# Row sums of a state-space stage broadcast by TensorE into PSUM instead of through DRAM and GpSimd

## What was changed

Each head's row of running sums is now broadcast to 128 partitions by a matmul of the sums with one column of the identity, into two PSUM banks taken from the tiles (which keep three of five). VectorE, not GpSimd, subtracts the column sums from it and writes `eb`. The factor dt moves from the turned x to the decays, where a scalar_tensor_tensor per head and part multiplies by dt and C.B; turning x becomes a plain copy on ScalarE. The exponential and the decays stand one unit later in the schedule than before, at two units and one unit ahead of y, with the new rows step at three. The round trip through DRAM goes.

```diff
     for j, n in enumerate(Y_AT):
-        place(n - 3, "exp", j)
-        place(n - 2, "decays", j)
+        place(n - 3, "rows", j)
+        place(n - 2, "exp", j)
+        place(n - 1, "decays", j)
         place(n, "y", j)
...
-    bx, by, bt, bst = c.pool(range(0, 5)), c.pool([5]), c.pool([6]), c.pool([7])
+    bx, brow, by, bt, bst = c.pool(range(0, 3)), c.pool(range(3, 5)), c.pool([5]), c.pool([6]), c.pool([7])
...
-        e.wait_ge(*v.at("cmT"))
-        e.dma_start(sums, cmT[:, :]).then_inc(*sums_landed.up("sums"))
-        e.wait_ge(*sums_landed.at("sums"))
-        for j in range(2):
-            row_load(e, j)
-        for j in range(2):
-            row_below(e, j)
-        for j in range(8):
-            if j < 6:
-                row_load(e, j + 2)
-                row_below(e, j + 2)
-            for i in (2 * j, 2 * j + 1):
-                e.wait_ge(*a.at(("z", i)))
-                e.wait_ge(*v.at(("y", i)))
-                e.tensor_tensor(zs(i), zs(i), xT[:, i, :], ALU.mult).then_inc(*g.up(("yz", i)))
+        for i in range(16):
+            e.wait_ge(*a.at(("z", i)))
+            e.wait_ge(*v.at(("y", i)))
+            e.tensor_tensor(zs(i), zs(i), xT[:, i, :], ALU.mult).then_inc(*g.up(("yz", i)))
...
@@ part_tensor @@
+        if what == "rows":
+            for p in range(2):
+                ps = brow.take(("ssm_row", i, p))
+                e.wait_ge(*ps.was)
+                for q in range(2):
+                    hd = 4 * i + 2 * p + q
+                    m = e.matmul(ps.t[:, q * 256:(q + 1) * 256], K["ident"][0:32, hd:hd + 1].to_broadcast([32, 128]), cmT[:, :])
+                m.then_inc(*t.up(("row", i, p)))
         if what == "y":
...
-            e.wait_ge(*v.at(("xt", 2 * i + 1)))
+            e.wait_ge(*a.at(("xt", 2 * i + 1)))
+            e.wait_ge(*v.at(("decays", i)))
...
-                e.wait_ge(*v.at(("decays", i, k // 2)))
...
@@ part_scalar @@
+        if what == "turn":
+            ps = c.psum.of(("ssm_xt", i))
+            e.wait_ge(*t.at(("xt", i)))
+            e.activation(xt[:, i, :, :], ps.t[:, 0:256].rearrange("p (h n) -> p h n", h=2), AF.Copy).then_inc(*a.up(("xt", i)))
+            c.psum.leave(("ssm_xt", i), a)
         if what == "exp":
...
-            e.wait_ge(*g.at(("rows", i)))
+            e.wait_ge(*v.at(("rows", i)))
...
@@ part_vector @@
-        if what == "turn":
...
-            e.tensor_tensor(xt[:, i, :, :].rearrange("p h (a d) -> p h a d", d=64), ps.t[:, 0:256].rearrange("p (h a d) -> p h a d", h=2, d=64),
-                            bc(dtc[:, :, 2 * i:2 * i + 2], 3, 64), ALU.mult).then_inc(*v.up(("xt", i)))
+        if what == "rows":
+            E = EB[i % 2]
+            e.wait_ge(*v.at("cols"))
+            if i > 1:
+                e.wait_ge(*t.at(("y", i - 2)))
+            for k, hd in heads(i):
+                ps = c.psum.of(("ssm_row", i, k // 2))
+                r = ps.t[:, k % 2 * 256:k % 2 * 256 + 256]
+                e.wait_ge(*t.at(("row", i, k // 2)))
+                e.tensor_scalar(E[:, k, 0:256], r, cmc[:, 0, hd:hd + 1], ALU.subtract, 0.0, ALU.min).then_inc(*v.up())
+                e.tensor_scalar(E[:, k, 256:384], r[:, 128:256], cmc[:, 1, hd:hd + 1], ALU.subtract, 0.0, ALU.min).then_inc(*v.up(("rows", i)))
+                if k % 2:
+                    c.psum.leave(("ssm_row", i, k // 2), v)
         if what == "decays":
...
-            for q in range(2):
-                x = E[:, 2 * q:2 * q + 2, :]
-                e.tensor_tensor(x, x, bc(CB[:, i // 2, :], 1, 2), ALU.mult).then_inc(*v.up(("decays", i, q)))
+            for k, hd in heads(i):
+                for part, cs in ((0, slice(0, 256)), (1, slice(256, 384))):
+                    e.scalar_tensor_tensor(E[:, k, cs], E[:, k, cs], dtc[:, part, hd:hd + 1], CB[:, hd // 8, cs], ALU.mult, ALU.mult).then_inc(*v.up(("decays", i)))
```

More of the change, by code:

```diff
@@ L2062, in mamba @@
     landed = c.event_signal("ssm_consts_landed", 16)
-    sums = c.nc.dram_tensor("ssm_sums", (32, T), F32).ap()
-    sums_landed, row_landed = c.event_signal("ssm_sums_landed", 16), [c.event_signal(f"ssm_row{i}_landed", 16) for i in range(2)]
-    bx, by, bt, bst = c.pool(range(0, 5)), c.pool([5]), c.pool([6]), c.pool([7])
+    bx, brow, by, bt, bst = c.pool(range(0, 3)), c.pool(range(3, 5)), c.pool([5]), c.pool([6]), c.pool([7])
     def sync(e):
@@ L2086, in gpsimd @@
         e.dma_start(drow[:, :], io["ssm_d"][0].partition_broadcast(128)).then_inc(*landed.up("consts"))
-        e.wait_ge(*v.at("cmT"))
-        e.dma_start(sums, cmT[:, :]).then_inc(*sums_landed.up("sums"))
-        e.wait_ge(*sums_landed.at("sums"))
-        for j in range(2):
-            row_load(e, j)
-        for j in range(2):
-            row_below(e, j)
-        for j in range(8):
-            if j < 6:
-                row_load(e, j + 2)
-                row_below(e, j + 2)
-            for i in (2 * j, 2 * j + 1):
-                e.wait_ge(*a.at(("z", i)))
-                e.wait_ge(*v.at(("y", i)))
-                e.tensor_tensor(zs(i), zs(i), xT[:, i, :], ALU.mult).then_inc(*g.up(("yz", i)))
-        S.g.mark("end")
[L2104 to L2119, removed]
+        for i in range(16):
+            e.wait_ge(*a.at(("z", i)))
+            e.wait_ge(*v.at(("y", i)))
+            e.tensor_tensor(zs(i), zs(i), xT[:, i, :], ALU.mult).then_inc(*g.up(("yz", i)))
+        S.g.mark("end")
     def tile_tensor(e, n):
@@ L2271, in part_vector @@
             c.psum.leave(("ssm_CB", i), v)
-        if what == "turn":
-            ps = c.psum.of(("ssm_xt", i))
+        if what == "rows":
+            E = EB[i % 2]
             e.wait_ge(*v.at("cols"))
-            e.wait_ge(*t.at(("xt", i)))
-            e.tensor_tensor(xt[:, i, :, :].rearrange("p h (a d) -> p h a d", d=64), ps.t[:, 0:256].rearrange("p (h a d) -> p h a d", h=2, d=64),
-                            bc(dtc[:, :, 2 * i:2 * i + 2], 3, 64), ALU.mult).then_inc(*v.up(("xt", i)))
-            c.psum.leave(("ssm_xt", i), v)
+            if i > 1:
[8 more added lines that the diff above has]
+                    c.psum.leave(("ssm_row", i, k // 2), v)
         if what == "decays":
```

## The computation

```python
z, xbc, dt = split_cols(h @ w_in, SSM_SPLITS)
xbc = conv(xbc, conv_w) + conv_b                 # causal, 4 taps
xbc = jax.nn.silu(xbc)
xs_, Bm, Cm = split_cols(xbc, (D_INNER, G * N, G * N))
dt = jax.nn.softplus(dt + dt_bias)
A = -jnp.exp(a_log)
a = dt * A                                       # per token and head, 32 heads
cum = jnp.cumsum(a)
y[l] = sum_{s <= l} (C[l] . B[s]) * exp(cum[l] - cum[s]) * dt[s] * x[s]
y = (y + d_skip * x) * silu(z)
out = rmsnorm(y) @ w_out
```

## Where the time went without the edit

| | |
|---|---|
| median of 3 runs | 2607.0 us (2605.1 to 2608.95) |
| profiled execution, its own time | 2608.95 us |
| its span | 2607.2 us |
| share of the span: PE, DVE, ACT, POOL | 92%, 75%, 55%, 12% |
| mean granted TensorE clock | 0.953 of full speed |
| chain that ended last, by engine | PE 78%, DVE 9%, ACT 4%, DMA 3%, POOL 3% |

### Its profile

The page is one execution under the profiler, slowest core; times in us unless marked ns, Lnnn a source line. Parts: engine busy times, 40 slices in busy tenths (PEclk is TensorE's granted clock), DMA queues, the critical chain, the costliest instruction groups (busy, mean ns, idle before and its releaser), DMA issues.

```text
span 2607.2 us, 32717 instructions
## 1 busy us (share of the span) xinstructions
PE 2400.3 (92%) x13786; PEld 2088.9 (80%) x13786; DVE 1958.6 (75%) x2112; ACT 1426.4 (55%) x1578; POOL 300.0 (12%) x338
## 2 busy tenths in 40 slices
PE   4877799897889999999999999998998998997998
PEld 3756699697778888888888888887887997886997
DVE  6756777686558898989898889886666775666675
ACT  3311444466647676767676777774444653434562
POOL 1101011037300000000000000001401110321110
PEclk9986899999979999999999999998998999998999
DMA  9662578543449999999999999985224554213551
GB/s 315 215 210 89 196 272 287 200 166 120 168 159 333 352 355 337 369 337 368 340 369 337 360 348 352 355 322 179 76 95 154 178 194 146 98 65 129 194 188 71
DMA packets 264740, 612.64 MB, mean 235 GB/s; under 512 B 18616, under 2 KB 33226, under 8 KB 264586
## 3 DMA queue, kind: packets, MB, share of 16 engines
q1 hardware_dynamic: 247808, 554.39, 59.0%
q0 software_dynamic: 15824, 55.72, 6.3%
q10 hardware_dynamic: 954, 0.37, 0.1%
HBM read 609.37 MB, written 1.08 MB: 234 GB/s over the span
## 4 chain that ended last, share of the span: by engine, by line
PE 78%; DVE 9%; ACT 4%; DMA 3%; POOL 3%; issue 2%; SPq 0%; PEldq 0%; PEld 0%; DVEq 0%; POOLq 0%; ACTq 0%
PE ps L132 76%; PE ps L136 2%; POOL eb L150 2%; DMA eb<-ssm_sums 1%; DMA slots<-in_hyb_mod_w 1%; DVE X L153 1%; DVE xn L153 1%; DVE macc L153 1%; DVE ul_in L145 1%; DMA beside<-in_dense_mod_w 1%; ACT uh_ffn L139 0%; DVE gate L153 0%; DVE gcv L153 0%; DVE xn L145 0%; ACT xn L139 0%
## 5 line engine op out<-in xcount | busy, mean ns | idle before, releaser
L145 DVE TENSOR_TENSOR ul_moe_w<-slots,uh_moe_w 128x2048 fp32r<-128x2048 f32 x334 | 762.6, 2291 | 109.6 <-ACT uh_moe_w L139 109.4
L139 ACT ACTIVATE uh_moe_w<-slots 128x2048 fp32r<-128x2048 f32 x334 | 640.3, 1918 | 216.8 <-PE ps L132 195.2
L132 PE MATMUL ps<-uh_moe_w,XGh 128*128 128x512 f32 x896 | 357.6, 399 | 3.1 <-DVE XGl L145 2.1
L132 PE MATMUL ps<-uh_moe_w,XGl 128*128 128x512 f32 x896 | 350.3, 391 | 0.0
L132 PE MATMUL ps<-ul_moe_w,XGh 128*128 128x512 f32 x896 | 349.8, 390 | 0.0
L145 DVE TENSOR_TENSOR ul_ffn<-slots,uh_ffn 128x2048 fp32r<-128x2048 f32 x62 | 142.1, 2292 | 101.3 <-ACT uh_ffn L139 101.3
L132 PE MATMUL ps<-HTf,uh_ffn 128*128 128x256 f32 x704 | 201.9, 287 | 2.8 <-DVE HTlf L145 2.8
L132 PE MATMUL ps<-HTlf,uh_ffn 128*128 128x256 f32 x704 | 201.4, 286 | 0.0
L132 PE MATMUL ps<-HTf,ul_ffn 128*128 128x256 f32 x704 | 201.4, 286 | 0.0
L132 PEld LDWEIGHTS ps<-uh_moe_w,XGh 128*128 128x128 f32 x896 | 168.8, 188 | 38.5 <-DVE XGl L145 2.2
L132 PEld LDWEIGHTS ps<-uh_moe_w,XGl 128*128 128x128 f32 x896 | 168.6, 188 | 35.8
(11 more groups left out here) (511 smaller groups left out, 5643.9 us busy)
## 6 DMA issues: line engine op xcount, KB each, us to landing
slots<-in_moe_w_gu SPq DMA_DIRECT2D x111, 2048.0 KB, 8.6
slots<-in_moe_w_down SPq DMA_DIRECT2D x56, 2048.0 KB, 8.0
slots<-in_w_up SPq DMA_DIRECT2D x20, 2048.0 KB, 7.9
slots<-in_w_in SPq DMA_DIRECT2D x14, 2048.0 KB, 9.0
slots<-in_dense_w_gu SPq DMA_DIRECT2D x10, 2048.0 KB, 10.1
slots<-in_ssm_w_in SPq DMA_DIRECT2D x10, 2048.0 KB, 8.5
slots<-in_w_down SPq DMA_DIRECT2D x10, 2048.0 KB, 8.2
slots<-in_dense_w_down SPq DMA_DIRECT2D x5, 2048.0 KB, 12.6
```

Of the source, the lines that this page charges most:

```text
L132: return self.e.matmul(o, lhsT, rhs, start=start, stop=stop, skip_group_check=skip) if self.e else DONE
L139: return self.e.activation(o, i, f, **kw) if self.e else DONE
L145: return self.e.tensor_tensor(o, a, b, op) if self.e else DONE
```

## Expected

The prediction took TensorE, busy in nearly all of the state-space tile loop, as the bound, with GpSimd's row work opening its holes. Its terms, -22.3 + 8 + 11 - 2 = -5 us, gave 2601.5 us, range 2590 to 2614.

## Measured

Run time went up by 1.2%.

The changed kernel takes 2641.0 us (median of 4 runs, 2631.0 to 2643.1) against 2606.7 us. The ratio is 1.0115, 95% interval 1.0094 to 1.0137: it is 1.15% slower. (These two medians alone give 1.0132. Four more runs of the changed kernel took 2632.2 to 2639.4 us, and the median of all eight is 2637.0 us. So the loss is 30 to 34 us; what follows compares by the ratios, and says so where the medians give another figure.)

What follows compares the result with a forecast made beforehand.

Steps and rivals of the forecast that it cites:

- The waits behind GpSimd's row work go, 22.3 us: State-space tile loop: taking away GpSimd's row work removes most of TensorE's 22.3 us idle, 21.4 us ending with ScalarE squares.
- The row products cost 8 us of TensorE: TensorE, tile loop: 32 added products of 256 columns, two instructions and 0.25 us each, priced from y matmuls: 8 us.
- VectorE gets 3 us more in a group, 24 us in all: VectorE, eight groups: eight subtractions and eight multiplies, about 5.6 us, replace 1.8 + 0.8 us; not last engine by sum.
- TensorE stands 1.6 us at each of seven groups, 11 us: Before y: chain from row matmuls through decays takes 11.2 us, TensorE has 9.6 us of work, so waits total 11 us.
- The case I had named for the slower side: Convolution between exponential and decays, or three PSUM banks delaying TensorE: holes 3.5 us or more, 25 together, 2615 us; slower 0.22.
- the main forecast: Whole kernel: 5 us faster, 2601.5 us; faster given 0.47, within 0.2% 0.31.
- Less idle time gives back 2 us of clock: TensorE, tile loop: less idle time should give back about 2 us of lower clock.
- Three PSUM banks for tiles may hold TensorE back: Slower side, tile loop: three PSUM banks instead of five may delay TensorE, an alternative reason for 25 us of holes.

## Review

### Why the prediction was wrong

I forecast 2601.5 us, 5 us faster; the kernel became slower by 34 us (2641.0 against 2606.7 us by the medians; ratio 1.0115, which is 30 us). **The main cause: in the changed order TensorE must wait for VectorE's decays in each of eight groups, 24.7 us in all, and the granted clock drops to half behind seven of these eight waits; lower clock stretches the same work by 17 us more than before.** With the rows, exponential and decays one unit earlier, and not one instruction fewer, the waits went, the clock of the loop rose from 0.86 to 0.99, and the kernel took 2595.9 us, 0.33% less than before the change.

Step by step:

- *The waits behind GpSimd's row work go, 22.3 us.* Right in the main: TensorE's wait for the squares fell from 21.4 to 1.8 us. With a wait of 1.1 us for a turned x, 2.9 us of such idle time stayed.
- *The row products cost 8 us of TensorE.* Mis-sized by half: they cost 2.0 us in a group, 16 us in all at full clock. I took the price from the y matmuls, 3,072 columns in 1.51 us or 0.49 ns a column. But these have a stationary side of 64 columns; the row products, with 128, take 0.97 ns a column (2,048 in 1.99 to 2.02 us). The number of contracted rows is not what differs: one instruction of the sums of squares, with 128 rows, 128 stationary columns and the same 256 moving ones, lasts 0.38 us, and one of the row products, with 32 rows, 0.37 us. The Trainium skill, "TensorEngine Tiling (Array Packing)", section "When to Use Tiling", gives a stationary side of 64 a factor of two by column tiling; the two rates in this trace differ by just that factor. Issuing every row product twice lengthened the loop by 30 us and left the waits for the decays at 24.5 us, so this work lies on the path.
- *VectorE gets 3 us more in a group, 24 us in all.* Right: its busy time in the loop rose from 121.4 to 146.5 us. It was not a limit by its sum: with rows, exponential and decays one unit earlier the loop took 165.9 us, with VectorE busy for 145.4 us of it.
- *TensorE stands 1.6 us at each of seven groups, 11 us.* The mechanism was right, the size was off. The time from the end of the tile two units ahead of y to the start of y was 9.9 us in the mean, not 8.3 (0.5 + 1.3 + 1.5 + 2.2 + 2.8): the decays took 3.1 us and not 2.8, a SiLU and a turned copy stood ahead of the table load on ScalarE in several groups, and a convolution (1.4 us) or the normalisation's steps came in between in four. The wait was 3.1 us in the mean, in eight groups. The case I had named for the slower side, 25 us of holes and 2615 us, was right in the holes and still 26 us short, since the row products and the clock were priced as in the main forecast. Its reasons held in part: a convolution came between in two of eight groups, and the banks held nothing back; that the sum of the holes met 25 us so closely is partly luck. With the decays again two instructions in a group, 1.3 us shorter, the turn of x back on VectorE and y free to start on the first pair of heads, the waits for the decays were 11.5 us, about what I had forecast, and the kernel took 2608.6 us.
- *Less idle time gives back 2 us of clock.* Wrong in sign, and the largest miss. TensorE's busy time in the loop rose by 33.4 us; 16 us are row products, so 17 us are the same work at a lower clock. I let the clock follow the sum of idle time, and it doesn't. Before, the 22.3 us of idle time held two holes of about 6 us with half clock behind them (0.50 from 680 to 685 us), and several of 2 to 3 us with a clock of 1.00 behind them. After, there were eight holes of 1.3 to 5.0 us, and the clock was at half behind seven: for 12 us behind one of 4.0 us, and for 11 us behind one of 5.0 us. What stands behind the holes differs too: before, a sum of squares and tiles; after, the f32 y matmuls and, in five groups, the next group's row products. Both matter. With the holes gone the same products ran at a clock of 0.99. With the holes left and every row product issued twice the loop's clock fell from 0.86 to 0.81, and to 0.50 even where TensorE had been busy for 15 us without a break and was at sixteen row instructions. How the 17 us divide between the holes and the products is not shown. Filling each hole with 24 idle matmuls brought the loop's clock to 0.97 and made the loop 15.9 us shorter, although 23 us of matmuls were added (the whole kernel took 2628.6 us, 7 us less by the ratios, whose intervals overlap). The Trainium skill, "TensorE: Matmul & The Clock Gate", Part 1, says that "the default state is throttled, and activity releases the throttle"; the filled holes agree. But TensorE's busy time in the profile is not a sure sign of it, as the doubled row products show.
- *Three PSUM banks for tiles may hold TensorE back.* They did not: no wait of TensorE ends with an eviction of a tile.

The loop's account: +16 us row products, +17 us lower clock, +5 us idle (27.6 against 22.3 us), together the 38.7 us by which it is longer. The 17 us are what the other terms leave. With rows, exponential and decays one unit earlier and the clock at 0.99, TensorE was busy for 22.4 us less with the same instructions; that is more than 17 us, as the loop before the change lost some time by the clock too (0.95). The forecast had -5 us for the loop. Of the 44 us between, 19 are the clock, 14 the waits for the decays, 8 the row products and 3 the idle time that stayed.

(The forecast's sum, -22.3 + 8 + 11 - 2, is -5.3 us, and from 2607.0 us it gives 2601.7; nothing hangs on it.)

### What to carry to other kernels

When a step is moved one place closer to its user in an in-order schedule, add up the chain that must fit between, instruction by instruction on every engine that it passes, with the unrelated work that stands in the same queues; sums of busy time don't show it. Here one place was worth 39 us of 2600. And price a TensorE hole at its length plus the half clock that may follow: here eight holes of 1.3 to 5.0 us, 24.7 us together, came with work that a lower clock made some 17 us longer than before. Take the price of a matmul from one with the same stationary width: here 64 columns and 128 differed by a factor of two.

### What the runs showed of the hardware that I had not expected

- The length of the hole just before does not tell the clock that follows: a hole of 3.04 us was followed by 5.8 us at a granted clock of 1.00, one of 2.47 us by 8.5 us at 0.55.
- The clock can fall with no hole ahead: it went from 1.00 to 0.50 while TensorE, busy since at least 550 us, worked on sixteen f32 instructions with 32 rows of contraction (562.96 to 567.4 us); with eight of them it stayed at 1.00.
- The half clock outlasts the hole by far: 12 us at 0.50 behind a hole of 4.0 us, with TensorE busy for 11.96 of them, and 11 us at 0.50 behind one of 5.0 us.
- An f32 product of 256 columns with 128 stationary columns is two instructions of 0.25 us each at full clock, also with only 32 rows of contraction; a tile matmul in fp32r of the same width is one instruction of 0.12 us.
